# Full score products before half ones, and values projected with tokens on the partitions

### What is the reference?

```python
def _mixer(h, ...):
    qa, ka, va, hq, hf, hi, hg = jnp.split(h @ w_in, offs, axis=-1)
    va = va.reshape(B, L, ATTN_KV_HEADS, HEAD_DIM)        # 2 heads of 64
    ...
    oa, nk, nv = _swa_prompt(qa, ka, va, sinks)           # window 128
    ...
    oh, S = _hgrn2(fq, kin, vin, logf, S0)                # 4 heads of 128
    y = jnp.concatenate([oa, oh], axis=-1).astype(h.dtype) @ w_out

def _hgrn2(q, k, v, logf, S0):                            # in chunks of C = 64
    def step(S, xs):
        b = jnp.cumsum(gc, axis=1)
        o = jnp.einsum('bthk,bhkv->bthv', qc * jnp.exp(b), S)
        dec = jnp.exp(jnp.where(causal, b[:, :, None] - b[:, None, :], -jnp.inf))
        a = jnp.einsum('bthk,bshk,btshk->bhts', qc, kc, dec)      # the scores
        o = o + jnp.einsum('bhts,bshv->bthv', a, vc)
        ...
```

### Which lines change?

In `rec_a` the four full products are issued first and the four half ones after them. The values are projected by `vrows`: for each block of 128 tokens, 8 matmuls with the tokens as the stationary side and the 128 value columns of the weight as the moving side, so that the result has tokens on the partitions. ScalarE copies it from PSUM straight into `Vaug`. The tile `vaT`, its transposes (`v_tr`) and the second copy are gone; the attention waits on the new copy.

```diff
+            def vrows(key):
+                R = slotp((u, "kv"))[0]
+                P = dense(key, a_d)
+                for m in range(N // 128):
+                    for kc in range(8):
+                        i = e.matmul(P[:, m * 128:(m + 1) * 128], lhsT=X[:, kc, m * 128:(m + 1) * 128], rhs=R[:, kc * 256 + 128:kc * 256 + 256],
+                                     start=(kc == 0), stop=(kc == 7))
+                i.then_inc(p_d.h, p_d.t(key))
...
                 fm((u, "k"), "kv", 0)
-                fm((u, "va"), "kv", 1)
+                vrows((u, "va"))
...
         def pv(u, m):
             if m == 0:
-                e.wait_ge(a_t.h, a_t["v", u])
+                e.wait_ge(a_d.h, a_d[u, "va"])
...
             for h in range(4):
                 e.matmul(ps[YB][:, h * 128:(h + 1) * 128], lhsT=kt[:, h, t0:t0 + 128], rhs=hq[:, h, t0:t0 + 128], start=True, stop=True)
+            for h in range(4):
                 i = e.matmul(ps[YB][64:128, h * 128 + 64:(h + 1) * 128], lhsT=kt[:, h, t0 + 64:t0 + 128], rhs=q1o[:, h, m, :], start=True, stop=True)
...
-        def v_tr(u):
-            bank(TB, a_t, ("v", u))
-            e.wait_ge(a_d.h, a_d[u, "va"])
-            for m in range(1 if u == 0 else 4):
-                i = e.transpose(psb[TB][:, m * 128:(m + 1) * 128], vaT[:, m * 128:(m + 1) * 128], identb[:])
-            i.then_inc(p_t.h, p_t.t(("v", u)))
...
-                copy_d((u, "va"), vaT[:, 0:N], P((u, "va"))[:, 0:N])
+                if u == 0:
+                    e.wait_ge(g_m.h, g_m["ones"])
+                copy_d((u, "va"), Vaug[:, 1:1 + NB, :, 0:64], P((u, "va"))[:, 0:N].rearrange("p (m g d) -> p m g d", m=NB, g=2))
...
-            if s == 4 and 1 <= u < NU:
-                e.wait_ge(p_t.h, p_t["v", u])
-                e.copy(out=Vaug[:, 1:5, :, 0:64], in_=psb[TB][:, 0:512].rearrange("p (m g d) -> p m g d", m=4, g=2)).then_inc(a_t.h, a_t.t(("v", u)))
```

More of the change, by code:

```diff
@@ L190, in program @@
     lf = [at_off(f"lf{c}", HOFF + (16 + 2 * c if c < 3 else 6) * 1024, [128, 512], F32) for c in range(4)]
-    vaT = at_off("vaT", HOFF + 5 * 1024, [128, 512], BF16)
     base[0] = HOFF + 22528
@@ L663, in prompt_steps @@
         def prompt_steps(u, s):
-            if s == 3 and 1 <= u < NU:
-                v_tr(u)
             w = who(u, s, 12)
@@ L691, in sample_steps @@
         def sample_steps(s):
-            if s == 3:
-                v_tr(0)
             if s == 6:
@@ L1021, in sample @@
         def sample(s):
[L1022 to L1025, removed]
             if s == 7:
```

### What does the profiler show before the change?

One profiled execution on the slowest core, in us unless ns is written; L12 is line 12 of the kernel. 1 busy time (PEld: TensorE's weight loads), 2 busy tenths in 40 slices (PEclk: granted clock), 3 DMA queues, 4 the chain that ended last, 5 costly groups with the idle time before them and its releaser, 6 DMA issues.

```text
span 2670.3 us, 43830 instructions; the slowest of 8 cores (2658.1 to 2670.3 us)
## 1 busy us (share of the span) xinstructions
PE 2528.1 (95%) x15089; PEld 1355.1 (51%) x15089; DVE 1191.8 (45%) x2077; ACT 890.4 (33%) x1408; POOL 385.8 (14%) x559
## 2 busy tenths in 40 slices
PE   6999999999946999989999999999999999999897
PEld 4657575756633544544544444444444444444573
DVE  1242424233332544644654654644644644645524
ACT  2112121212123344354354354254364353353220
POOL 2010101010120100301201301201301301201201
PEclk9999999999978999999999999999999999999999
DMA  9959524335586854365444444355344444444431
GB/s 172 149 141 163 170 56 99 80 83 98 134 212 156 243 178 158 111 212 191 121 141 153 116 164 150 99 178 158 91 170 143 119 150 135 127 155 136 139 111 56
DMA packets 121860, 374.95 MB, mean 140 GB/s; under 512 B 18816, under 2 KB 37248, under 8 KB 118528
## 3 DMA queue, kind: packets, MB, share of 16 engines
q1 hardware_dynamic: 89504, 274.09, 32.1%
q0 software_dynamic: 32144, 98.05, 19.4%
HBM read 360.70 MB, written 95.68 MB: 171 GB/s over the span
## 4 chain that ended last, share of the span: by engine, by line
PE 84%; DMA 5%; DVE 4%; issue 3%; ACT 2%; SPq 1%; POOL 1%; DVEq 0%; POOLq 0%; ACTq 0%
PE ps L458 24%; PE ps L462 23%; PE ps L473 20%; PE ps L504 4%; PE ps L644 3%; PE ps L515 3%; PE ps L448 1%; DMA W13R<-w13a 1%; DMA row<-x1d 1%; DMA row<-x2d 1%; DVE lf L1184 1%; DMA ring<-scr_win 1%; PE ps L575 1%; PE ps L605 1%; DVE row L1135 1%
## 5 line engine op out<-in xcount | busy, mean ns | idle before, releaser
L458 PE MATMUL ps<-Xu,ring 128*128 128x512 bf16 x1584 | 377.3, 381 | 13.0 <-DMA ring<-scr_w13a 11.9
L462 PE MATMUL ps<-Xu,ring 128*128 128x512 bf16 x1584 | 374.5, 379 | 0.0
L473 PE MATMUL ps<-Wbig,hT 128*128 128x512 bf16 x1584 | 354.9, 380 | 0.0
L473 PE MATMUL ps<-Wbig,hTp 128*128 128x512 bf16 x1320 | 289.1, 379 | 0.0
L1150 DVE TENSOR_TENSOR hT<-tg,ps 128x512 bf16<-128x512 f32 x198 | 135.8, 687 | 329.8 <-PE ps L462 285.1
L458 PE MATMUL ps<-Xp,W13R 128*128 128x320 bf16 x1760 | 276.9, 300 | 3.2 <-DMA W13R<-w13a 3.2
L1150 DVE TENSOR_TENSOR hTp<-silp,ps 128x320 bf16<-128x320 f32 x220 | 106.9, 488 | 384.2 <-PE ps L462 384.2
L462 PE MATMUL ps<-Xp,W13R 128*128 128x320 bf16 x1760 | 275.9, 300 | 0.0
L462 PEld LDWEIGHTS ps<-Xu,ring 128*128 128x128 bf16 x1584 | 155.2, 98 | 187.4 <-issue 0.8
L458 PEld LDWEIGHTS ps<-Xu,ring 128*128 128x128 bf16 x1584 | 149.7, 98 | 186.1 <-issue 23.3
L504 PE MATMUL ps<-Xu,ring 128*128 128x512 bf16 (+1 forms) x1008 | 205.7, 364 | 37.6 <-DMA ring<-scr_win 30.4
(11 more groups left out here) (169 smaller groups left out, 2504.2 us busy)
## 6 DMA issues: line engine op xcount, KB each, us to landing
ring<-scr_w13b SPq DMA_DIRECT2D x176, 512.0 KB, 3.9
ring<-scr_win SPq DMA_DIRECT2D x99, 512.0 KB, 4.8
ring<-scr_w13a SPq DMA_DIRECT2D x44, 512.0 KB, 3.8
x1d<-row SPq DMA_DIRECT2D x33, 512.0 KB, 2.9
row<-x1d POOLq DMA_DIRECT2D x33, 512.0 KB, 4.7
x2d<-row SPq DMA_DIRECT2D x33, 512.0 KB, 5.0
row<-x2d POOLq DMA_DIRECT2D x33, 512.0 KB, 5.4
y<-row SPq DMA_DIRECT2D x33, 512.0 KB, 5.5
```

The lines of the kernel that those rows point to most:

```text
L458: i = e.matmul(P[:, 0:hi - lo], lhsT=W[:, o + kc * 256:o + kc * 256 + 128], rhs=X[:, kc, lo:hi], start=(kc == 0), stop=(kc == 7))
L462: i = e.matmul(P[:, 0:hi - lo], lhsT=W[:, o + kc * 256 + 128:o + kc * 256 + 256], rhs=X[:, kc, lo:hi], start=(kc == 0), stop=(kc == 7))
L473: i = e.matmul(P[:], lhsT=H[:, j, m * 128:(m + 1) * 128], rhs=Wbig[:, j * 1024 + h * 512:j * 1024 + (h + 1) * 512], start=(j == 0), stop=( ...
```

### How fast was the old version?

| what | value |
|---|---|
| time, median of 3 | 2673.68 us (2668.93 to 3099.38) |
| profiled execution | 2671.86 us, span 2670.3 us |
| span of the 8 cores | 2658.1 to 2670.3 us |
| TensorE matmul busy | 2528.1 us, 95% of the span |
| TensorE weight loads | 1355.1 us, 51% (they overlap the matmuls) |
| VectorE busy | 1191.8 us, 45% |
| ScalarE busy | 890.4 us, 33% |
| share of the chain that ended last | PE 84%, DMA 5%, DVE 4%, ACT 2% |
| full score products (L604), 128 | 29.1 us busy |
| half score products (L605), 128 | 27.8 us busy |

### What was expected?

The prediction took TensorE, busy for 95% of the span, as the limit. From 2673.7 us it took 18.6 us for the scores and 1.1 us for the values, giving 2654 us, range 2645 to 2666 us.

### What happened to the run time?

Run time went down by 0.66%.

The kernel after took 2657.02 us (median of 5 runs, 2651.34 to 3086.92) against 2676.55 us before, measured beside it. The ratio is 0.9934 with a 95% interval of [0.9916, 0.9952], so 0.66% faster, some 18 us; the medians lie 19.5 us apart. The far upper ends of both kernels' times are runs in which some cores had a lower granted clock, and they are not in the ratio.

What follows compares the result with a forecast made beforehand.

Steps and rivals of the forecast that it cites:

- A switch between forms is the price, not either form or its size: Recurrence score products: each switch between full and half tile costs 0.15 us; eight switches become two.
- The size of the saving in one block: Score products of one recurrence block: 1.22 us falls to 0.64 us, saving 0.58 us, 18.6 us over 32 blocks.
- The prediction's other case: Score products: half tiles stay at 0.15 us each, a block saves only 0.29 us, 9.3 us in all, time 2663 us.
- All of it lies on TensorE's own queue, so I count it in full: Whole kernel: the 18.6 us from scores and 1.1 us from values both come off the time in full.
- The values: Value projection: 32 small matmuls at 1.82 us replace 1.73 us plus 0.23 us of transposes, 1.1 us less over 8 units.
- The way to a slower kernel that the prediction named: Half tiles stay slow and the values' 32 matmuls cost 0.15 us each, 4.9 us for 1.96 us, ending at 2688 us.

### Why was the prediction nearly right, and which of its steps missed?

The main cause of the measured gain is the reordering of the recurrence's score products. TensorE takes a matmul on 128 columns of the array or on 64, and each change between the two forms costs about 0.1 us: full and half in turn, the eight products of a block took 1.22 us; four full and then four half ones take 0.56 us. That is 0.66 us less in each of 32 blocks. With this reordering alone, and the values as before, the kernel took 2657.3 us against 2674.31 us, a ratio of 0.9927 [0.9906, 0.9949]; the whole change has 0.9934 [0.9916, 0.9952].

**A switch between forms is the price, not either form or its size.** This was forecast and it held. It was a guess for the half products: the trace before had four full tiles in a row, at 0.057 us each, but nowhere two half ones. With six switches instead of eight the products took 1.01 us. With the half product made full, so that no switch was left, the old order took 0.34 us, although the second product still overwrote part of the first one's result and more of it than before (this kernel's scores are not the reference's; it serves for its timing). With the half tile moved to the first 64 columns (a timing too) it took 1.22 us again, so a change of width is what costs. Where neighbours are alike the next weight load starts ahead of its product, at a change it starts with it, and one load takes 0.10 to 0.11 us; whether it is this load alone that is lost is open. The Trainium skill, page "TensorEngine Tiling (Array Packing)", section "Tiling Modes", states that changing the tiling mode, and not only the tile, drains TensorE. The trace agrees that only a change of mode costs: 0.15 us from start to start across a change, 0.057 us between two full products.

**The size of the saving in one block.** The prediction took 0.64 us for the new order, with half products behind each other at 0.057 us, the distance of full ones. They are cheaper: the four half ones with the switch behind them take 0.24 us, of which a switch is some 0.15 us, so the other three are about 0.03 us each. The block takes 0.56 us. The saving of a block, forecast as 0.58 us, is 0.66 us; this term was 0.08 us too small, 2.6 us over 32 blocks. The prediction's other case, half products at 0.15 us each even behind each other and 2663 us in all, did not come.

**"All of it lies on TensorE's own queue, so I count it in full" failed.** In each of the 8 prompt units, the second block gives its 0.66 us back, 5.3 us in all. Two chains behind it, TensorE needs a PSUM bank that VectorE empties only after the attention's products, and those wait for ScalarE's table load and exponential, a path that starts ahead of the score products. In the kernel after, TensorE waits there 8 times, 6.2 us in all; the distance from the second block to the third is 35.27 us before and after. With six switches the wait is 2.7 us, with none 8.1 us: it grows by what the products save. With VectorE told to empty the bank first, the wait is gone and the distance is 34.33 us, which shows the bank as the cause. The kernel then took 2651.92 us, ratio 0.9922 [0.9899, 0.9945] to the kernel before; this interval overlaps that of the change, and over all units its trace shows 3.3 us less than the change's and not the 7.5 us that the stretch alone would give, so how much of it reaches the time is not shown. The kernel before already lost 0.27 us there in each unit, to be seen as 2.00 us between two chains that need 1.73 us; the prediction had looked only at the first block of a unit.

**The values.** Forecast was 1.82 us for 32 small matmuls in place of 1.73 and 0.23 us, 1.1 us less in 8 units. They take 1.79 us, 0.17 us less in each of 8 units, 1.4 us in all. With the values alone changed the kernel took 2677.02 us against 2674.31 us, a ratio of 1.0018 [0.9987, 1.0049], in which 1.4 us can't be seen, so that it reaches the time is not shown. The way to a slower kernel that the prediction named, small matmuls that don't hide their weight loads at 0.15 us each, didn't come about: they cost 0.056 us each. ScalarE's work fell from 890.4 to 886.0 us by the second copy that is gone. TensorE's wait for ScalarE's copies of q went from 17.3 to 16.1 us, and another core of the kernel before shows 15.7 us, so nothing can be read from that.

**The sum.** 24 blocks at 0.66 us are 15.8 us, the values add 1.4 us: 17.2 us. Of the 24, the 8 fourth blocks are counted and not read by themselves: from a fourth block to the next unit's first the mean fell from 96.63 to 95.53 us, 1.10 us, where 0.66 and 0.17 us were due. The ratio says 17.7 us (0.66% of 2676.55) with an interval of 12.8 to 22.5 us. The prediction had 19.7 us. Its total came so close in part by luck: the saving in a block was 2.6 us too small over all blocks, and 5.3 us were counted that don't reach the time.

### What carries over to other kernels?

Where matmuls on 64 and on 128 columns of the array stand in turn, group them by form: about 0.1 us came back for each change of form taken out. A half-sized product that forces such a change can be dearer than a full one that loads twice the weights in the same form. And before a saving on the busiest engine's queue is counted at every place where it occurs, follow each kind of place for one period: the distance between two starts that stays the same to 0.02 us while the work between them shrinks names the places that another path holds.

### What did the runs show that was not expected?

- Alternating full and 64-wide moving products in one form cost 0.34 us for eight, 0.04 us each, so doubling the stationary side of the half product was faster (0.34 against 0.56 us) than the tidy grouping. This is a timing and no replacement as it stands: it puts other values into the upper right quarter of the scores.
- In the kernel after, a weight load of 64 columns takes 110 ns (median), one of 128 columns 98 ns. The Trainium skill, page "TensorEngine Tiling (Array Packing)", section "Restrictions", says that column tiling disables the fast weight load; the two durations fit that, and with the half product's stationary side made 128 columns wide its load took 98 ns as well, but no run here varied the fast load by itself.
- The attention's scores are a third form, 64 rows by 128 columns, twice with different rows. Both matmuls of a pair have 385 ns and the pair has 0.39 us in the timeline of the kernel after (1022.93), and the next instruction starts 0.32 us behind the first of them. A single 512-wide matmul takes 0.216 us from start to start, two in turn would need 0.43 us, so they run side by side. The rest, 0.10 us, has the size of a switch; no run here took it apart.
